# Seven block products in place of eight in part of an FFN's gate and up

**Profile.** The page is one execution under the profiler, slowest core; times in us unless marked ns, Lnnn a source line. Parts: engine busy times, 40 slices in busy tenths (PEclk is TensorE's granted clock), DMA queues, the critical chain, the costliest instruction groups (busy, mean ns, idle before and its releaser), DMA issues.

```text
span 2517.7 us, 30560 instructions
## 1 busy us (share of the span) xinstructions
PE 2440.5 (97%) x11620; PEld 2000.9 (79%) x11620; DVE 1793.1 (71%) x1751; ACT 1082.6 (43%) x1243; POOL 223.2 (9%) x397
## 2 busy tenths in 40 slices
PE   4899999999999999999999999999999999999999
PEld 3679448888888888879997778788788888888887
DVE  6878887888888888778785445865688555555565
ACT  2035124444444444464346557644544444444443
POOL 4412210111111111001110000000011000000000
PEclk8899999999999999999999999999999999999999
DMA  9999996898889888647985555355588555555654
GB/s 367 382 337 354 403 358 225 308 328 313 312 321 328 317 318 323 209 152 279 341 291 162 166 172 161 117 184 200 198 320 285 191 192 185 197 184 192 208 184 150
DMA packets 291262, 643.01 MB, mean 255 GB/s; under 512 B 21883, under 2 KB 34749, under 8 KB 290269
## 3 DMA queue, kind: packets, MB, share of 16 engines
q1 hardware_dynamic: 234512, 436.45, 50.8%
q0 software_dynamic: 56096, 205.02, 21.8%
q10 hardware_dynamic: 556, 0.18, 0.0%
HBM read 639.47 MB, written 2.13 MB: 255 GB/s over the span
## 4 chain that ended last, share of the span: by engine, by line
PE 86%; DVE 5%; DMA 4%; ACT 4%; issue 1%; POOL 0%; DVEq 0%; ACTq 0%; POOLq 0%
PE PS L1783 84%; DMA R<-in_w_ada 3%; DVE R L1093 2%; ACT WHI L580 1%; DVE WLO L1073 1%; DMA RAW<-in_w_ffn_gate 1%; PE PS L2013 1%; PE PS L1907 1%; PE PS L1938 0%; DVE H L1243 0%; ACT R L658 0%; ACT L945 0%; ACT L588 0%; DVE H L1242 0%; ACT L937 0%
## 5 line engine op out<-in xcount | busy, mean ns | idle before, releaser
L1073 DVE TENSOR_TENSOR WLO<-RAW,WHI 128x1024 fp32r<-128x1024 f32 x760 | 929.7, 1225 | 610.3 <-ACT WHI L580 608.0
L580 ACT ACTIVATE WHI<-RAW 128x1024 fp32r<-128x1024 f32 x760 | 805.5, 1061 | 1118.3 <-PE PS L1783 1103.0
L1783 PE MATMUL PS<-WHI,H 128*128 128x512 f32 x4064 | 1263.1, 392 | 5.7 <-DVE WLO L1073 5.0
L1783 PEld LDWEIGHTS PS<-WHI,H 128*128 128x128 f32 x4064 | 755.0, 188 | 173.8 <-DVE WLO L1073 16.0
L1783 PE MATMUL PS<-WLO,H 128*128 128x512 f32 x2032 | 792.1, 390 | 0.0
L1783 PEld LDWEIGHTS PS<-WLO,H 128*128 128x128 f32 x2032 | 381.4, 188 | 80.8
L1093 DVE SCALAR_TENSOR_TENSOR R<-R,CA 128x1024 f32<-128x1024 f32 x326 | 417.6, 1281 | 36.7 <-DMA R<-in_w_ada 29.7
L1783 PE MATMUL PS<-WHI,HID 128*128 128x512 f32 x1280 | 395.2, 390 | 0.0
L514 POOL DMA_DIRECT2D R<-in_w_ada x284 | 150.9, 531 | 1586.7 <-DVE R L1090 555.1
L1783 PEld LDWEIGHTS PS<-WHI,HID 128*128 128x128 f32 x1280 | 239.3, 188 | 49.0
L1783 PE MATMUL PS<-WLO,HID 128*128 128x512 f32 x640 | 249.1, 389 | 0.0
(11 more groups left out here) (233 smaller groups left out, 1233.7 us busy)
## 6 DMA issues: line engine op xcount, KB each, us to landing
R<-in_w_ada POOLq DMA_DIRECT2D x348, 512.0 KB, 6.7
RAW<-in_w_in SPq DMA_DIRECT2D x88, 1024.0 KB, 5.6
RAW<-in_w_ffn_in SPq DMA_DIRECT2D x88, 1024.0 KB, 5.0
RAW<-in_w_ffn_gate SPq DMA_DIRECT2D x44, 1024.0 KB, 6.9
RAW<-in_w_ffn_up SPq DMA_DIRECT2D x44, 1024.0 KB, 5.3
RAW<-in_w_ffn_down SPq DMA_DIRECT2D x44, 1024.0 KB, 8.3
RAW<-in_w_ffn_out SPq DMA_DIRECT2D x44, 1024.0 KB, 5.0
RAW<-in_w_out SPq DMA_DIRECT2D x32, 1024.0 KB, 7.3
```

Of the source, the lines that this page charges most:

```text
L580: nc.scalar.activation(WHI[j][:, :, :], RAW[slot][:, 2 * half:2 * half + 2, :], ACT.Copy)\
L1073: nc.vector.tensor_tensor(WLO[j][:, :, :], RAW[slot][:, 2 * half:2 * half + 2, :], WHI[j][:, :, :].bitcast(F32), ALU.subtract).then_inc(lo ...
L1783: return nc.tensor.matmul(o, a, b, start=start, stop=stop, skip_group_check=True)
```

**Old kernel.**

| what | before |
|---|---|
| time, median of 3 | 2518.96 us (2517.67 to 2519.2) |
| span of the profiled execution, as the profile gives it | 2517.7 us |
| granted TensorE clock, mean | 0.992 of full speed |
| TensorE matmul busy | 2440.5 us, 97% |
| TensorE weight load busy | 2000.9 us, 79% |
| VectorE busy | 1793.1 us, 71% |
| ScalarE busy | 1082.6 us, 43% |
| GpSimd busy | 223.2 us, 9% |
| chain that ended last | TensorE 86%, VectorE 5%, DMA 4%, ScalarE 4% |

**Computes.**

```python
def _layer(x, c_act, pos, ...):
    ...
    h2 = _rms(x, g_norm2) * (1 + sc2) + sh2
    gate, up = jnp.split(h2 @ w_ffn_in, 2, axis=-1)
    x = x + gt2 * ((jax.nn.silu(gate) * up) @ w_ffn_out)
    return x
```

**Change tried.** In 7 of the 11 turns of the second FFN (blocks 3 to 9), the K tiles come in four groups of four. Two of them (0 and 1) are computed by Winograd's form of the 2 x 2 block product: the block rows are the two token halves, the block columns gate and up, and the inner blocks the two halves of the K group. Seven block products ("pieces", six matmuls each) take the place of eight. The activations' four sums are made once, before the first turn, on GpSimd and split. The weights' four sums per group are made in every turn on VectorE (`column_sum`), then split like loaded weights. The results are put together on VectorE from six PSUM banks. The order in a turn is seven pieces, four plain steps, seven pieces, four plain steps, eight down steps: 30 subs instead of 24. The ring becomes four deep there, the hidden tile is transposed and split in two halves, and the turns are written out instead of a hardware loop.

```diff
+NS = 2
+SEVEN_FIRST, SEVEN_LAST = 3, NF - 1
+PER_SEVEN = 24 + 3 * NS
+GATE_END, UP_END = 20, 22
...
+def part_of(at):
+
+    block, place = divmod(at, 11)
+    if at >= UP_END:
+        return 8 + (at - UP_END) // 2, None, at % 2
+    if place < 7:
+        return 4 * block + (place == 2), block, place
+    return 4 * block + 2 + (place - 7) // 2, None, (place - 7) % 2
...
@@ sync: the loads
+                elif c.unit.at - 4 >= U_SEVEN:
+                    end = unit_end(c.unit.at - 4)
+                    sp.wait_ge(lo_done, dve_lows(end))
+                    if sums_of(c.unit.at - 4):
+                        sp.wait_ge(u_done, sums_of(c.unit.at - 4))
...
+                    for q in (0, 2, 1, 3):
+                        load(wg, 4 * q, i * COLS)
+                        load(wu, 4 * q, ucol + i * COLS)
+                    for n in range(4):
+                        load(wd, (i - 1) * 4, n * COLS)
...
@@ scalar: one turn
+                            if at == 9:
+                                act.wait_ge(half_t, turn + 1)
+                                nc.scalar.activation(HID[:, 0:2, 0:T], MISC.rearrange("p (a b) -> p a b", a=2), ACT.Copy)\
+                                    .then_inc(half_hi, 1)
+                            if at == 11:
+                                act.wait_ge(hid_t, c.hid.value(1))
+                                nc.scalar.activation(HID[:, 2:4, 0:T], MISC.rearrange("p (a b) -> p a b", a=2), ACT.Copy)\
+                                    .then_inc(hid_hi, 1)
...
@@ vector: the weight sums and one turn
+                def column_sum(turn, q, n):
+
+                    unit, at = U_SEVEN + 12 * turn + 4 * q, 4 * (NS * turn + q)
+                    g, u = RAW[unit % 4], RAW[(unit + 1) % 4]
+                    of = lambda m: USUM[(at + m) % 5]
+                    one, two = ((g[:, 0:2, :], u[:, 0:2, :]), (of(0), u[:, 2:4, :]), (u[:, 0:2, :], u[:, 2:4, :]),
+                                (of(1), g[:, 2:4, :]))[n]
+                    if n == 0:
+                        landed_unit(dve, unit)
+                        landed_unit(dve, unit + 1)
...
+                    nc.vector.tensor_tensor(of(n), one, two, ALU.add).then_inc(u_done, 1)
...
+                        for at in range(PER_SEVEN):
+                            unit, q, e = part_of(at)
+                            if q is None:
+                                low(RAW[(U_SEVEN + 12 * turn + unit) % 4][:, 2 * e:2 * e + 2, :])
+                            else:
+                                low(seven_source(turn, q, e))
+                            if 7 <= at < 11:
+                                column_sum(turn, 1, at - 7)
+                            if at in (1, 3):
+                                add_down(2 + at // 2, 4)
+                            if at == 9:
+                                dve.wait_ge(half_hi, turn + 1)
+                                nc.vector.tensor_tensor(HID[:, 0:2, T:2 * T], half, HID[:, 0:2, 0:T].bitcast(F32),
+                                                        ALU.subtract).then_inc(half_lo, 1)
+                            if at == 11:
+                                dve.wait_ge(hid_hi, c.hid.value(1))
+                                nc.vector.tensor_tensor(HID[:, 2:4, T:2 * T], half, HID[:, 2:4, 0:T].bitcast(F32),
+                                                        ALU.subtract).then_inc(hid_lo, 1)
...
+                            if at == UP_END + 4:
+                                dve.wait_ge(gate_done, c.hid.value(1))
+                                dve.wait_ge(seven_ev, 8 * turn + 8)
+                                nc.vector.tensor_tensor(G, WY_SUM, G, ALU.mult).then_inc(up_done, 1)
+                            if at in (UP_END + 5, UP_END + 7):
+                                add_down((at - UP_END - 5) // 2, 4)
+                            if at >= UP_END + 4 and turn < N_SEVEN - 1:
+                                column_sum(turn + 1, 0, at - UP_END - 4)
...
@@ tensor: a piece, and one turn
+                def piece(out_, high, low, first, last):
+
+                    j, _ = ring(c.sub.at)
+                    low_ready()
+                    for k in range(2):
+                        mm(out_, high(k), WHI[j][:, k, :], first and k == 0)
+                        mm(out_, low(k), WHI[j][:, k, :], False)
+                        ins = mm(out_, high(k), WLO[j][:, k, :], False, last and k == 1)
+                    ins.then_inc(pe_sub, 1)
+                    c.sub.at += 1
...
+                        if first:
+                            pe.wait_ge(free["A"], c.A.value())
+                        piece(bank("A", 0), *plain(4 * q, 0), first, last)
+                        piece(bank("A", 1), *plain(4 * q + 2, 0), first, False)
...
+                        piece(bank("B", 0), *mixed(3), first, False)
+                        piece(bank("B", 1), *mixed(0), first, last)
...
+                        if first:
+                            pe.wait_ge(free["C"], c.C.value())
+                        piece(bank("C", 0), *mixed(1), first, last)
+                        piece(bank("C", 1), *mixed(2), first, last)
...
+                        piece(bank("D", 0), *plain(4 * q + 2, 1), first, False)
+                        if q == 0:
...
+                            pe.wait_ge(up_done, c.hid.value(1))
+                            half_turn(0)
+                        for half in range(2):
+                            both_halves(bank("A", 1), bank("D", 0), 8 + 4 * q + 2 * half, False, q == 1 and half == 1)
+                            if q == 0 and half == 0:
+                                pe.wait_ge(half_lo, turn + 1)
+                                half_turn(1)
+                        if q == 0:
+                            pe.wait_ge(hid_lo, c.hid.value(1))
+                        for half in range(2):
+                            both_halves(bank("B", 0), bank("D", 1), 8 + 4 * q + 2 * half, q == 0 and half == 0,
+                                        q == 1 and half == 1)
...
+                    pe.wait_ge(q1_copied, turn + 1)
+                    pe.wait_ge(seven_ev, 8 * turn + 5)
+                    for n in range(4):
+                        group("AC"[n % 2], kind="T", src=HID, units=1)
```

More of the change, by code:

```diff
@@ L113, with dve_lows, unit_end, sums_of @@
 DOWN_LAST = [(0, 0), (0, 1), (1, 0), (1, 1), (0, 2), (1, 2), (0, 3), (1, 3)]
-RING3 = ((2 * U_FFN1, 2 * U_WIN2 + 30), (2 * U_WOUT2 + 8, 2 * N_UNITS))
+RING3 = ((2 * U_FFN1, 2 * U_WIN2 + 30), (2 * U_WOUT2 + 8, 2 * U_FFN2 + 64))
+NS = 2
+SEVEN_FIRST, SEVEN_LAST = 3, NF - 1
+N_SEVEN = SEVEN_LAST - SEVEN_FIRST
+U_SEVEN = U_FFN2 + 8 + 12 * 2
+SUB_SEVEN = 2 * U_SEVEN
+PER_SEVEN = 24 + 3 * NS
+GATE_END, UP_END = 20, 22
+U_AFTER, SUB_AFTER = U_SEVEN + 12 * N_SEVEN, SUB_SEVEN + PER_SEVEN * N_SEVEN
+N_SUBS = 2 * N_UNITS + 3 * NS * N_SEVEN
+def dve_lows(s):
+    return s - native_before(s)
+def part_of(at):
[5 more added lines that the diff above has]
+    return 4 * block + 2 + (place - 7) // 2, None, (place - 7) % 2
+def unit_end(unit):
+    if unit < U_SEVEN:
+        return 2 * unit + 2
+    if unit >= U_AFTER:
+        return SUB_AFTER + 2 * (unit - U_AFTER) + 2
+    turn, at = divmod(unit - U_SEVEN, 12)
+    first = SUB_SEVEN + PER_SEVEN * turn
+    if at >= 8:
+        return first + UP_END + 2 * (at - 8) + 2
+    return first + at // 4 * 11 + (2, 3, 9, 11)[at % 4]
+def sums_of(unit):
+    turn, at = divmod(unit - U_SEVEN, 12)
+    if not 0 <= turn < N_SEVEN or at >= 8 or at % 4 > 1:
+        return 0
+    return 4 * (turn * NS + at // 4) + 4 - at % 4
+def place_of(s):
+    if s < SUB_SEVEN:
+        return (s - RING3[1][0]) % 3
+    return (s - SUB_SEVEN) % 4 if s < SUB_AFTER else (s - SUB_AFTER) % 3
 def ring(s):
@@ L123, in ring @@
         return s % 2, s
+    if s >= SUB_SEVEN:
+        before = [n for n in range(max(s - 8, RING3[1][0]), s) if place_of(n) == place_of(s)]
+        return place_of(s), s - before[-1] if before else 0
     for first, last in RING3:
@@ L212, in build @@
         WLO2 = place("WLO2", [P, 2, COLS], F32R)
+        here[0] = arena + 4 * T * 64
+        WHI3 = place("WHI3", [P, 2, COLS], F32R)
+        WLO3 = place("WLO3", [P, 2, COLS], F32R)
+        AHI, ALO = [], []
+        for n, at in enumerate((32, 48, 56)):
+            here[0] = arena + 4 * T * at
+            AHI.append(place(f"AHI{n}", [P, 4, 2, P], F32R))
+            ALO.append(place(f"ALO{n}", [P, 4, 2, P], F32R))
         here[0] = end
@@ L378, in row_from_dram, with ffn_by_sevens @@
                 sp.dma_start(GT_ROW, row_dram[k:k + 1, :].to_broadcast([P, D])).then_inc(gt_row, 16)
+            def ffn_by_sevens(k, wg, wu, ucol, wd, gate_up, down):
+                gate_up(0)
+                gate_up(1)
+                down(0)
+                gate_up(2)
+                down(1)
+                for i in range(SEVEN_FIRST, SEVEN_LAST):
+                    for q in (0, 2, 1, 3):
[3 more added lines that the diff above has]
```

(256 more changed lines are left out.)

33 lines of the change are left out of this document (27 added, 6 removed).

**Predicted.** TensorE was taken to set the time, 2500 us if it never waited, with waits for VectorE on top. Per turn -2.7 + 1.8 + 1.1 + 1.0 = +1.2 us, 8 us in seven, gave 2527 us, between 2511 and 2541.

**Effect.** Slower: a run takes 0.59% more time than it did.

| | before | after |
|---|---|---|
| median | 2518.32 us (4 runs, 2517.13 to 2519.2) | 2534.26 us (4 runs, 2533.67 to 2534.38) |
| span of the profiled execution | 2517.7 us | 2532.0 us |
| TensorE matmuls in the profile | 11620 | 11536 |

The kernel became slower: the ratio is 1.0059, with a 95% interval of 1.0045 to 1.0073, or 15.9 us between the medians. The profiled execution after took 2533.67 us for its span of 2532.0.

What follows compares the result with a forecast made beforehand.

Steps and rivals of the forecast that it cites:

- What TensorE saves: Second FFN: six matmuls fewer for each of two K-tile groups, 2.7 us a turn, 19 us over seven turns.
- VectorE's work of a turn fits: VectorE in a turn: about 60 us of work against TensorE's 63.6, so the total fits but the order does not.
- That 1.8: First plain group: second half of the transposes waits for the first half's low part, 10.4 us against TensorE's 8.7.
- the six operations: VectorE's queue before the first hidden half's low part: three low parts, three weight sums; with that part 8.0 us.
- Up's wait: Up needs the second half's low part: three VectorE operations and 0.69, 4.4 us against 3.2 of TensorE's work: 1.1.
- The wait at the head of a turn: Next turn's sums wait for a late-freed slot, and the add that frees PSUM comes about 1 us late.
- +1.2 us a turn, 8 us in seven: Net change of a turn in the second FFN: -2.7 + 1.8 + 1.1 + 1.0, 8 us slower over seven turns.

**Why the direction was right and the size too small.**

The forecast was 8 us slower, 2527; the kernel became 15.9 us slower, 2534.3. The main cause is the one that the forecast named: low parts of the hidden tile that come late in VectorE's queue. They stop TensorE for 17.8 us, nearly as much as the 19 us that the saved matmuls give. What the forecast left out is the way into the seven turns and out of them, 7.7 us.

**What TensorE saves** was put at 2.7 us a turn, 19 in all. The trace has 84 matmuls fewer, 19 us at 0.227 each. The saving is real: with the two hidden low parts moved forward and the ring of four begun one slot further the kernel took 2509.0 us against 2519.9 for the kernel before, 10.9 us faster. Of the 8 us that this lacks, the trace shows 5.7 as gaps: 2.5 at the entry and 3.2 in front of the third down groups.

**The main cause: hidden low parts late in VectorE's queue.** The forecast said that VectorE's work of a turn fits and that its order does not: the second half of the transposes would wait 1.8 us, and the first matmuls of up 1.1. The trace shows gaps of 1.85 and 0.75 us a turn, 17.8 us over seven turns. Moving these two operations ahead of neighbouring low parts and weight sums, with all work kept, gave back 20.8 us and left no such gap. Leaving out the sums of six turns gave 22.1. So it is the order and not the amount: with the order and the ring mended TensorE is busy 59.81 of 60 us while VectorE does 53.30.

**That 1.8 met 1.85 so closely is partly luck.** Two sizes in it were off and cancel. The low part before the six operations came about 0.5 us later than the earliest time that the forecast took (it ended at 2109.98, a split and a subtraction after the third block product would have been 2109.5), because VectorE was already working through a row of low parts. And the six operations and the half's own low part took 7.4 us instead of 8.0, because each was priced at its length, 1.23 us, while VectorE's operations that wait for nothing start 1.13 to 1.14 us apart. **Up's wait was put too high**, at 1.1 instead of 0.75, by the same pricing alone.

**The wait at the head of a turn** was put at 1.0 us a turn: the next turn's sums wait for a late load, and the add that frees PSUM comes late. The mechanism is there (VectorE stood 1.47 us for the load in front of the sum that the add stands behind), but it stops the third down group, before the head of the next turn, and costs 2.9 us in the kernel, under 0.5 a turn.

**The step that failed is the sum itself, "+1.2 us a turn, 8 us in seven".** It priced an inner turn and multiplied, and put the borders at nothing without a reason. Inner turns measured 67.0 to 67.25 us against 66.2, so +0.8 to +1.05 where +1.2 was forecast. That is close, but the terms named in the sum make only about +0.4 of it (-2.7 + 1.85 + 0.75 + 0.5); the rest is small delays that the forecast does not have. The way in and out cost 7.7 us on top: a gap of 4.94, 1.64 of slow matmuls behind it and 1.1 at the exit. The ring of four began with the slot that the last step of the ring of three still read, so the first split waited until TensorE had run dry, and its pipeline was filled again from nothing. Beginning the ring one slot further took 6.9 us off, all of the slow matmuls and the exit gap among them. The half of the entry gap that stays, 2.4 us, is by the trace again VectorE's queue: the add that frees PSUM stands behind sums and low parts. No run moved that add.

About 4 us of the 14.3 us in the span are spread over all steps in pieces below 0.12 us, and 0.8 us lie ahead of the second FFN. No run here took them apart, so their cause stays open.

**What to carry to other kernels.**

An engine that has time enough in a turn can still stop the bottleneck: look for each of its operations at what stands in front of it in its queue, and put first what TensorE waits for soonest. Where work is moved between stages with different buffer rings, ask for the first item which buffer it takes and who read that last, and price the way in and out of the stage apart from its inner turns. To tell too much work from a bad order, run the same work in another order: here two operations in another place were worth 20.8 us, and leaving out 48 operations instead only 1.3 more.

**What the runs showed of the hardware.**

VectorE's operation of 128x1024 float32 is listed with 1.22 us, but operations that need not wait start 1.13 to 1.14 us apart, three low parts in a row take 3.48 us, and two of 128x512 with 0.68 us start 0.60 us apart. A queue is priced with the distance of the starts, and its last operation with its length. The Trainium skill, VectorE: DVE Perf Modes, section "The TRN2 errata", gives 58 + elements cycles at 0.96 GHz for one operation, and 151 + elements as measured for a float32 tensor_tensor. As estimates for 1024 elements the first makes 1.127 us, which is near the distance seen here (1.13 to 1.14), the second 1.224, which is near the length (1.22).

After a gap of 4.94 us TensorE's granted clock was 0.50, its lower level of 1.2 GHz, from 1968 to 1970 us. The first pair of matmuls took 1.19 us and the fourth 0.62, as elsewhere; the slow ones cost 1.64 us. The kernel with the low parts moved and the one without sums had the same gap of 4.94 us and lost 2.3 and 2.5 us behind it, so the loss differed between these three executions. After the gap of 2.55 us with the ring rotated the clock stayed at 1.00 and the first pair took 0.70. The Trainium skill, TensorE: Matmul & The Clock Gate, Part 1, says that the clock passes half its pulses after an idle time; the trace agrees with that behind the longer gap, with 0.50.
